# A two-layer hybrid decoder step: later first loads, merged sample heads, and bf16 weight copies stored one group earlier

## The diff under test

Six things. (1) The loads of the first pooling weights, of the output projection and of the first three weight pieces are issued behind the second pooling window step of the first group, not behind its sum of squares; the third group's rows wait for an `up` step of the first group. (2) The planner's landing estimates of the second group's rows and of the fold change. (3) In the sample attention the two key/value heads share one bank and one instruction where there were two of each. (4) `stored_in` gives groups 0 and 1 in place of 1 and 2. (5) Layer 0's seventh and eighth groups exchange sizes (384, 512 in place of 512, 384), and in layer 1 the sample tile moves into the last group (384, 384 in place of 512, 256). (6) Layer 1's pooling weights are loaded with the first weight conversion, not behind layer 0's last input projection.

```diff
 GROUPS = [
+    [["M", (0, 0, 3)], ..., [(1, 3, 4)], [(1, 7, 3)], [(1, 10, 4)], [(1, 14, 2), "S"]],
     [["M", (0, 0, 3)], ..., [(1, 3, 4)], [(1, 7, 4)], [(1, 11, 3)], [(1, 14, 2), "S"]],
-    [["M", (0, 0, 3)], ..., [(1, 3, 4)], [(1, 7, 4)], [(1, 11, 3), "S"], [(1, 14, 2)]],
 ]
...
-        self.landing = {..., ("fd", 0, 0): 80.0, ("sq", self.groups[1], 1, 0): 46.0}
+        self.landing = {..., ("fd", 0, 0): 82.0, ("sq", self.groups[1], 1, 0): 54.0}
...
 def stored_in(q):
-    return 1 + q % 2
+    return q % 2
...
         def se(t, T):                                  # ScalarE, sample attention
-            for kv, u in enumerate(use["ss", t, T]):
-                sT = sts_t[(T % 2) * 2 + kv]
-                act.wait_ge(V_SSNK, 2 * c + kv + 1)
-                act.activation(out=P_t[:, (T % 2) * 2 + kv, :], in_=ps_t[u.bank][:, 0:256], func=AF.Exp, ...).then_inc(FREE[u.bank], 1)
-                act.activation(out=sT[:, 5:6], in_=sT[:, 4:5], func=AF.Exp).then_inc(A_SSNK, 1)
+            u = use["ss", t, T][0]
+            sT = sts_t[T % 2]
+            act.wait_ge(V_SSNK, c + 1)
+            for kv in range(2):
+                r = act.activation(out=P_t[:, (T % 2) * 2 + kv, :], in_=ps_t[u.bank][:, kv * 256:kv * 256 + 256], func=AF.Exp, ...)
+            r.then_inc(FREE[u.bank], 1)
+            act.activation(out=sT[:, 10:12], in_=sT[:, 8:10], func=AF.Exp).then_inc(A_SSNK, 1)
...
         for s in STEPS:                                # GpSimd
             if k == "sq":
                 squares(s[1], s[2], s[3])
-                if s == ("sq", groups[0], 1, 7):
+            elif k == "w":
+                window(s[1], s[2])
+                if s == ("w", groups[0], 1):
                     pool.dma_start(out=pw_t[:], in_=pool_w[0]).then_inc(D_PW, 16)
                     pool.dma_start(out=wout_t[:], in_=w_out[0]).then_inc(D_WOUT[0], 16)
                     for p in range(3):
                         load_up(p)
                         load_dn(p)
-            elif k == "w":
-                window(s[1], s[2])
...
             elif k == "cvt":
+                if s[1] == 0:
+                    u = use["fd", 0, 3][1]
+                    pool.wait_ge(FULL[u.bank], u.k + 1)
+                    pool.dma_start(out=pw_t[:], in_=pool_w[1]).then_inc(D_PW, 16)
...
-            elif k == "win1":
-                u = use[plan.last_in][-1]
-                pool.wait_ge(FULL[u.bank], u.k + 1)
-                pool.dma_start(out=pw_t[:], in_=pool_w[1]).then_inc(D_PW, 16)
...
         def load(g, c):                                # SyncE, rows of a group
             if g.i == 1 and c == 0:
                 sp.wait_ge(D_WIN[0][2], 16)
+            if g.i == 2 and c == 0:
+                u = use["up", 2][0]
+                sp.wait_ge(FULL[u.bank], u.k + 1)
```

More of the change, by code:

```diff
@@ L27 @@
 GROUPS = [
+    [["M", (0, 0, 3)], [(0, 3, 4)], [(0, 7, 4)], [(0, 11, 4)], [(0, 15, 1), (1, 0, 3)], [(1, 3, 4)], [(1, 7, 3)], [(1, 10, 4)], [(1, 14, 2), "S"]],
     [["M", (0, 0, 3)], [(0, 3, 4)], [(0, 7, 4)], [(0, 11, 4)], [(0, 15, 1), (1, 0, 3)], [(1, 3, 4)], [(1, 7, 4)], [(1, 11, 3)], [(1, 14, 2), "S"]],
-    [["M", (0, 0, 3)], [(0, 3, 4)], [(0, 7, 4)], [(0, 11, 4)], [(0, 15, 1), (1, 0, 3)], [(1, 3, 4)], [(1, 7, 4)], [(1, 11, 3), "S"], [(1, 14, 2)]],
 ]
@@ L136, in __init__ @@
         first = self.groups[0]
-        self.landing = {("sq", first, 1, 0): 12.0, ("qkv", first.tiles[0]): 25.0, ("u", first, 0): 33.0, ("fd", 0, 0): 80.0,
-                        ("sq", self.groups[1], 1, 0): 46.0}
+        self.landing = {("sq", first, 1, 0): 12.0, ("qkv", first.tiles[0]): 25.0, ("u", first, 0): 33.0, ("fd", 0, 0): 82.0,
+                        ("sq", self.groups[1], 1, 0): 54.0}
         self.nw = {}
@@ L203, in cost @@
                 "nm": [("dve", 1.5)], "pt": [("pe", 0.5), ("act", 1.0) if st[-1] == 0 else ("dve", 0.7)], "pv": [("pe", 0.65), ("act", 0.6)],
[L204 to L208, removed]
+                "fd": [("pe", 0.45), ("act", 0.6), ("dve", 0.6)], "kc": [("pe", 0.5), ("act", 1.0)], "ss": [("pe", 0.6), ("dve", 2.0)],
+                "se": [("act", 1.5)], "st": [("pe", 0.3), ("act", 0.65), ("dve", 0.4)], "sv": [("pe", 0.6), ("dve", 0.35)],
+                "sa": [("pe", 0.1), ("act", 0.35)]}[k]
+    BANKS = {"rs": 1, "u": 1, "qkv": 2, "tr": 1, "trs": 2, "sc": 2, "pt": 1, "pv": 1, "op": 1, "fd": 2, "kc": 1, "ss": 1, "st": 1, "sv": 1, "sa": 1}
     HELD = {"rs": "nx", "sc": "ex", "ss": "se"}
@@ L696, in build_program @@
     st_t = sbn("stat", 2, [128, 64])
-    sts_t = sbn("stats", 4, [128, 8])
+    sts_t = sbn("stats", 2, [128, 16])
     ps_all = stack.enter_context(nc.psum_tensor("ps_all", [128, 8, 512], F32))
@@ L958, in ss @@
         def ss(t, T):
-            us = use["ss", t, T]
+            u = use["ss", t, T][0]
             free(use["kc", t, T][0])
@@ L963, in ss @@
                     free(b)
-            for kv, u in enumerate(us):
-                claim(u)
+            claim(u)
+            for kv in range(2):
                 for j_ in range(4):
@@ L968, in ss @@
                     lt = qS_t[:, (kv * 16 + s_) * 32:(kv * 16 + s_ + 1) * 32]
-                    o = ps_t[u.bank][32 * j_:32 * j_ + 32, :]
+                    o = ps_t[u.bank][32 * j_:32 * j_ + 32, kv * 256:kv * 256 + 256]
                     pe.matmul(o[:, 0:128], lhsT=lt, rhs=kcT_t[:, j_, kv, :], start=True, stop=True, tile_position=(0, 32 * j_))
                     r = pe.matmul(o[:, 128:256], lhsT=lt, rhs=kS_t[:, kv, :], start=True, stop=True, tile_position=(0, 32 * j_))
-                r.then_inc(FULL[u.bank], 1)
+            r.then_inc(FULL[u.bank], 1)
         def st(t, T):
[L975 to L981, removed]
+            u = use["st", t, T][0]
+            free(use["ss", t, T][0])
+            claim(u)
+            out = ps_t[u.bank].bitcast(BF16)
+            for kv in range(2):
+                for hf in range(2):
+                    c = (kv * 2 + hf) * 128
+                    r = pe.transpose(out=out[:, c:c + 128], in_=P_t[:, (T % 2) * 2 + kv, hf * 128:(hf + 1) * 128], identity=ident_t[:])
+            r.then_inc(FULL[u.bank], 1)
         def sv(t, T):
+            u = use["sv", t, T][0]
             pe.wait_ge(D_VC[T % 2], 16 * (s_index(t, T) // 2 + 1))
-            for kv, u in enumerate(use["sv", t, T]):
-                free(use["st", t, T][kv])
-                claim(u)
+            free(use["st", t, T][0])
+            claim(u)
+            for kv in range(2):
                 pt = PT_t[:, (T % 2) * 2 + kv, :, :]
                 for j_ in range(4):
-                    dst = ps_t[u.bank][32 * j_:32 * j_ + 32, 0:64]
+                    dst = ps_t[u.bank][32 * j_:32 * j_ + 32, kv * 64:(kv + 1) * 64]
                     pe.matmul(dst, lhsT=pt[:, 0, 32 * j_:32 * j_ + 32], rhs=vc_t[T % 2][:, j_, kv * 64:(kv + 1) * 64], start=True, stop=False,
@@ L994, in sv @@
                                   tile_position=(0, 32 * j_))
-                r.then_inc(FULL[u.bank], 1)
+            r.then_inc(FULL[u.bank], 1)
         def sa(t, T):
[L998 to L1003, removed]
+            u = use["sa", t, T][0]
+            free(use["sv", t, T][0])
+            claim(u)
+            pe.transpose(out=ps_t[u.bank].bitcast(BF16)[:, 0:128], in_=a_t[:, (T % 2) * 128:(T % 2) * 128 + 128], identity=ident_t[:]).then_inc(FULL[u.bank], 1)
         pe.wait_ge(D_ID, 16)
@@ L1120, in exps @@
             if before:
-                b = use["st", before[-1], 3][1] if before[-1].kind == "S" else use["pt", before[-1], h][0]
+                b = use["st", before[-1], 3][0] if before[-1].kind == "S" else use["pt", before[-1], h][0]
                 filled(b)
@@ L1164, in se @@
             c = s_index(t, T)
-            for kv, u in enumerate(use["ss", t, T]):
-                sT = sts_t[(T % 2) * 2 + kv]
-                act.wait_ge(V_SSNK, 2 * c + kv + 1)
-                act.activation(out=P_t[:, (T % 2) * 2 + kv, :], in_=ps_t[u.bank][:, 0:256], func=AF.Exp, bias=sT[:, 2:3], scale=SCALE,
-                               accum_out=sT[:, 3:4]).then_inc(FREE[u.bank], 1)
-                act.activation(out=sT[:, 5:6], in_=sT[:, 4:5], func=AF.Exp).then_inc(A_SSNK, 1)
+            u = use["ss", t, T][0]
+            sT = sts_t[T % 2]
+            act.wait_ge(V_SSNK, c + 1)
+            for kv in range(2):
+                r = act.activation(out=P_t[:, (T % 2) * 2 + kv, :], in_=ps_t[u.bank][:, kv * 256:kv * 256 + 256], func=AF.Exp,
+                                   bias=sT[:, 4 + kv:5 + kv], scale=SCALE, accum_out=sT[:, 6 + kv:7 + kv])
+            r.then_inc(FREE[u.bank], 1)
+            act.activation(out=sT[:, 10:12], in_=sT[:, 8:10], func=AF.Exp).then_inc(A_SSNK, 1)
         def st(t, T):
-            for kv, u in enumerate(use["st", t, T]):
-                filled(u)
-                copy(PT_t[:, (T % 2) * 2 + kv, :, :].rearrange("p f t -> p (f t)"), ps_t[u.bank].bitcast(BF16)[:, 0:256]).then_inc(FREE[u.bank], 1)
+            u = use["st", t, T][0]
+            filled(u)
```

(35 more changed lines are left out.)

## The computation

```
for l in range(2):                                   # prompt rows hp (2064 per sequence), sample rows hs (8 per sequence)
    q, k, v, u = split(rmsnorm(h, ln1[l]) @ w_in[l])   # 512 | 128 | 128 | 512
    q, k = rope(q), rope(k)                            # partial
    a  = attention(q, k, v, window 128, sinks)         # prompt: 128-row blocks; sample: 128 cached keys + 8 new ones
    pm = (window means of u over 2/4/8/16 rows - u) @ pool_w[l] * pool_scale[l]
    h  = h + concat(a, pm) @ w_out[l]
    h  = h + relu(rmsnorm(h, ln2[l]) @ w_up[l])**2 @ w_down[l]   # 1024 -> 4096 -> 1024
y = rmsnorm(h, ln_f)          # also returned: the last keys, values and pooling rows of each sequence
```

## Baseline

| | us |
|---|---|
| time before, median of 3 | 2827.85 |
| profiled execution, its time | 2829.71 |
| its span, slowest core (core 5) | 2828.1 |
| TensorE matmuls busy | 2627.0 (93%) |
| VectorE busy | 1440.6 (51%) |
| ScalarE busy | 1396.5 (49%) |
| GpSimd busy | 751.8 (27%) |

### Its profile

How to read it: one execution, slowest core, us unless ns; L and a number is a source line. 1 busy time by engine, 2 the same in 40 slices (tenths; PEclk the granted TensorE clock), 3 DMA queues, 4 the chain that set the end, 5 groups by cost and what they waited for, 6 DMA issues and landing times.

```text
span 2828.1 us, 49922 instructions; the slowest of 8 cores (2804.5 to 2828.1 us)
## 1 busy us (share of the span) xinstructions
PE 2627.0 (93%) x14692; PEld 1294.8 (46%) x14692; DVE 1440.6 (51%) x3438; ACT 1396.5 (49%) x3354; POOL 751.8 (27%) x921
## 2 busy tenths in 40 slices
PE   3499999999999999997899999999999999997997
PEld 1144444444444444454555444444444444443456
DVE  2554454636464545453455565564746474553523
ACT  1454544545454545453455455555545454643543
POOL 3223323232313221222222232314232322422211
PEclk9599999999999999998999999999999999998999
DMA  9045996866575757588645343453434344541546
GB/s 177 28 75 94 197 200 173 211 170 191 156 204 135 192 133 200 162 218 201 189 140 179 113 157 120 127 172 106 158 127 149 120 142 134 141 145 38 166 151 223
DMA packets 158307, 432.41 MB, mean 153 GB/s; under 512 B 25760, under 2 KB 57632, under 8 KB 157216
## 3 DMA queue, kind: packets, MB, share of 16 engines
q1 hardware_dynamic: 132080, 358.07, 39.2%
q0 software_dynamic: 24672, 70.53, 17.1%
q10 hardware_dynamic: 1296, 0.63, 0.1%
HBM read 446.33 MB, written 78.77 MB: 186 GB/s over the span
## 4 chain that ended last, share of the span: by engine, by line
PE 81%; DVE 5%; DMA 4%; issue 3%; POOL 3%; ACT 1%; SPq 1%; DVEq 0%; POOLq 0%; ACTq 0%
PE ps_all L810 29%; PE ps_all L796 29%; PE ps_all L936 8%; PE ps_all L840 5%; PE ps_all L828 4%; PE ps_all L897 2%; POOL s_acc L1494 2%; DMA s_h<-xT 1%; PE ps_all L884 1%; PE ps_all L913 1%; DMA s_win<-w_in 1%; DMA s_wup<-up_bf 1%; DVE s_P L1233 1%; DVE s_xm L1251 1%; DVE s_stat L1356 1%
## 5 line engine op out<-in xcount | busy, mean ns | idle before, releaser
L796 PE MATMUL ps_all<-s_xm,s_wup 128*128 128x512 bf16 (+3 forms) x4608 | 1023.2, 364 | 35.7 <-DMA s_wup<-up_bf 15.5
L810 PE MATMUL ps_all<-s_aT,s_wdn 128*128 128x512 bf16 (+3 forms) x4608 | 1020.5, 365 | 31.4 <-DVE s_h L1386 22.6
L1386 DVE TENSOR_TENSOR s_h<-s_h,ps_all 128x512 f32<-128x512 f32 (+3 forms) x720 | 462.0, 645 | 899.7 <-PE ps_all L810 729.3
L1147 ACT ACTIVATE ps_all<-ps_all 128x512 f32<-128x512 f32 (+3 forms) x576 | 317.2, 551 | 741.5 <-PE ps_all L796 741.1
L796 PEld LDWEIGHTS ps_all<-s_xm,s_wup 128*128 128x128 bf16 x4608 | 443.1, 98 | 497.2 <-issue 76.3
L810 PEld LDWEIGHTS ps_all<-s_aT,s_wdn 128*128 128x128 bf16 x4608 | 443.8, 98 | 494.9 <-issue 68.2
L1494 POOL TENSOR_TENSOR s_acc<-s_acc,s_sq 128x512 f32<-128x512 f32 (+3 forms) x270 | 319.3, 1182 | 260.6 <-ACT s_sq L1069 239.9
L1151 ACT ACTIVATE s_aT<-ps_all 128x512 bf16<-128x512 f32 (+3 forms) x576 | 324.0, 562 | 53.5 <-ACT ps_all L1147 1.1
L1069 ACT ACTIVATE s_sq<-s_h 128x512 f32<-128x512 f32 (+3 forms) x360 | 209.7, 593 | 247.0 <-DVE s_h L1386 129.1
L1494 POOL TENSOR_TENSOR s_acc<-s_sq 128x512 f32<-128x512 f32 (+3 forms) x45 | 53.0, 1179 | 758.2 <-ACT s_sq L1069 758.2
L1126 ACT ACTIVATE s_P<-ps_all,s_stat 128x256 bf16<-128x256 f32 x520 | 239.2, 480 | 14.0 <-DVE s_stat L1363 13.8
(11 more groups left out here) (125 smaller groups left out, 1758.2 us busy)
## 6 DMA issues: line engine op xcount, KB each, us to landing
s_wup<-up_bf SPq DMA_DIRECT2D x248, 512.0 KB, 3.9
s_wdn<-dn_bf SPq DMA_DIRECT2D x248, 512.0 KB, 4.6
s_wup<-w_up POOLq DMA_DIRECT2D x40, 512.0 KB, 9.0
s_wdn<-w_dn POOLq DMA_DIRECT2D x40, 512.0 KB, 12.4
s_h<-xT SPq DMA_DIRECT2D x40, 256.0 KB, 15.6
h_mid<-s_h SPq DMA_DIRECT2D x40, 256.0 KB, 10.8
s_h<-h_mid SPq DMA_DIRECT2D x40, 256.0 KB, 5.0
yT<-s_h SPq DMA_DIRECT2D x20, 512.0 KB, 3.9
```

The costliest lines, as they stand in the source:

```text
L796: r = pe.matmul(ps_t[u.bank][:, 0:g.n - g.c0], lhsT=wup_t[p % 3][:, k, (i % 2) * 128:(i % 2) * 128 + 128], rhs=x[:, k, g.c0:g.n], start=(k ...
L810: r = pe.matmul(ps_t[u.bank][:, 0:g.n - g.c0], lhsT=wdn_t[p % 3][:, fc, (c % 2) * 128:(c % 2) * 128 + 128], rhs=aT_t[S // 8 % 2][:, fc, 0: ...
L1147: act.activation(out=x, in_=x, func=AF.Relu).then_inc(A_RL, 1)
L1386: dve.tensor_tensor(out=h, in0=h, in1=ps_t[u.bank][:, 0:g.n - g.c0], op=ALU.add).then_inc(FREE[u.bank], 1)
```

## Timing with the edit

Change in run time: -2.4%.

The changed kernel takes 2761.65 us at the median of four runs, 66.5 us less than the 2828.16 us beside it; the ratio is 0.976, with a 95% interval of 0.9741 to 0.9779. The forecast was 2804 us, 2778 to 2832: the direction was right, the gain nearly three times as large as expected.

The account below looks back on a forecast made before the run. The prediction took TensorE to bound the kernel, busy 2627 of 2828 us, leaving some 200 us of gaps to win from. Its terms (-15, -5, +3, -3, -3, -1) summed to -24 us, so 2804 us, range 2778 to 2832.

Parts of the forecast that it names:

- Start: Kernel start: second group's rows land some 20 us sooner, squares placed later; 15 us gained of ScalarE's 22 us wait.
- Groups one and two: First two groups' MLP: 32 of 80 casting loads become bf16 loads; 5 us gained, 3 given back for slots awaiting stores.
- way to a slower kernel: First group's weight slots: load, use, store starves TensorE about 2 us at each of 16 pieces; about 2850 us; slower 0.14.
- Earlier load of layer 1's pooling weights: Second layer's pooling weights: loading them earlier takes away one wait of 6.6 us, of which 3 us counted.
- Layer 0's exchanged groups: Layer 0's seventh and eighth groups, sizes exchanged: the prediction gives no term for this.
- Merging the sample heads: Sample attention: merging frees ScalarE and VectorE, which seldom hold TensorE; 1 us gained.
- Layer 1's new groups: End: 384 and 384 columns replace 512 and 256, whose short group loaded queues; longer final norm counted; 3 us gained.

## Looking back

### Why the prediction was right on the start and far too small in all

The main cause of the measured 66.5 us is one that the forecast gave almost nothing: in the tail, the output projection and the norm of the group with the sample tile stood behind the last `up` step of the MLP before it, where no MLP step was left to fill TensorE. The last three groups took 419.3 us before and 388.6 us after, 30.7 us less, about half of the gain.

- **Start, forecast 15 us of ScalarE's 22 us wait, from rows of the second group that land some 20 us sooner.** Right, in mechanism and size: they landed at 41.5 us in place of 72.8, the wait is gone, the stage to the first MLP matmul fell by 13.1 us, and with the old start put back into the changed kernel it was 14.8 us longer.
- **Groups one and two, forecast 5 us gained by 32 fewer casting loads and 3 us given back.** The stage of these two groups took 288.1 us before, 285.0 us with the earlier stores and the old start, and 289.9 us in the changed kernel, so the net is +1.8 us instead of -2. The stores were forecast to make the first group's slots wait; with them and the old start TensorE waited only 1.5 us for casting loads there. It is the new start that gave back 4.9 us: with it that wait is 12.7 us, while the held rows of the third group land together with the first group's next weight pieces. This is read from the landing times; holding those rows alone was not tried. Both differences lie within the scatter of the cores (up to 12 us in one execution). The forecast's way to a slower kernel, 2 us of starving at each of 16 pieces, did not come about.
- **Earlier load of layer 1's pooling weights, forecast 3 us of a 6.6 us wait.** A wrong cause: in the kernel before the load had landed at 1298 us, 67 us before that wait ended, and what ended it was VectorE's scaling of the weights. With layer 0's old group list in the changed kernel the load landed at 614 us, yet a wait of 5.8 us stood there, and the stage took 573.6 us against 573.8 before.
- **Layer 0's exchanged groups: no term at all in the forecast.** They are worth 8.8 us around the layer boundary (573.6 against 564.8 us) and 7.6 us over layer 1's first six groups (913.4 against 905.8): the changed kernel with layer 0's old sizes put back took 2780.6 to 2783.4 us. This is one of the two steps that failed: a term put at nothing without a reason. At the boundary the waits for weights went; why the groups after it run faster too is open.
- **Merging the sample heads, forecast 1 us, because ScalarE and VectorE seldom hold TensorE.** This is the other step that failed, and the larger one. That argument reads the merge as engine time. But the merge also halves the banks that a sample step holds and lowers the planner's costs, and so changes the order of all engines. Alone it brings the last three groups from 419.3 to 394.5 us: behind the eighth group's projection five MLP steps then stand ahead of that group's own first `up` step, where there was none. Whether the banks or the costs moved the order was not tried.
- **Layer 1's new groups, forecast 3 us, by queue load and the length of the final norm.** A wrong mechanism. The list alone brings the last three groups to 401.6 us, since the eighth group no longer holds the sample tile and 12 MLP steps cover its norm; but then the last group's projection is serial, with none. With merged heads the list is worth nothing (388.3 us with the old one, 388.6 us with the new).
- The merge and layer 1's list are in part the same gain: 24.8 and 17.7 us each alone, 30.7 us in the changed kernel. On top of the list the merge adds 13.0 us.

The place could have been seen before: in the stretch from 2560 to 2620 us TensorE was busy for 40.3 of 60 us at a granted clock of 0.80, and the load engines at 0.09. The list of waits showed none above 6 us there, and this is why it was passed over: the time went into many short waits of a serial chain, into work that had no MLP beside it, and into the lower clock. On the slowest cores TensorE's idle time is 44.5 us of the last 424 us before and 23.6 us of the last 390 after, so about 21 us of the 34 were gaps, and the other 13 us were busy time, 379.5 against 366.4 us. The Trainium skill (Perfetto Trace Analysis, "Optimization Strategy") advises to look for an engine's gaps within a regime and at what ends them, and says that interleaving regimes may improve performance too. These traces agree on the second.

### What to carry to other kernels

Where a planner fixes one order for all engines, a change of a step's cost or of the banks it holds is a change of the order: before pricing it by engine time, look at where each group's last serial chain (projection, norm) falls between the steps that should cover it. Here a stretch with a lower clock, idle load queues and no long wait was such an exposed chain. A wait on a step that prepares weights is no wait on their load: look when the load landed. Two changes that each moved the chain under cover did not add up (24.8 and 17.7 us alone, 30.7 us together); only runs with one of them showed that.

### What the runs showed of the hardware

- The serial stretch also cost clock: the granted clock was 0.80 over 2560 to 2620 us, where TensorE had been idle for a third of the time, against 1.00 from 2460 to 2580 us in the changed kernel. In the kernel before, the granted clock was 0.5, the lower of its two levels (1.2 and 2.4 GHz), from 2603 to 2613 us, in and behind a wait of 3.83 us, and eight equal `dn` matmuls took nearly twice as long there as right behind it:

```profile
2608.91 3.57 PE L810 MATMUL ps_all<-s_aT,s_wdn 128*128 128x512 bf16 x8
...
2614.53 1.89 PE L810 MATMUL ps_all<-s_aT,s_wdn 128*128 128x512 bf16 x8
```

- Not all long matmul times are clock. The sixteen input-projection matmuls at 2583.77 us took 3.99 us, against 2.76 us at 2430 us, with the clock at 1.00 in both places: the first eight started 0.39 us apart, each behind a VectorE instruction that writes its input, and these too started 0.39 us apart. The profile counts such a stretch as busy.
- Equal code differed by core: the stage of groups 6 to 9 took 570.9 to 579.1 us on the eight cores of one execution before, and 562.3 to 566.1 us after, while groups 3 to 5, where TensorE waited at most 3.0 us on the slowest core, agreed within 1.8 us. The slowest core gained more than the median one.
